# Projections of a two-layer trunk: one fp32 matmul per step in place of three fp32r matmuls of split operands

## The chip, the cores and the metric

The program runs on one core of a Trainium2 chip. The metric is the device time of one execution in microseconds (us). Engines are named as in the profile: PE is the matrix engine (TensorE), PEld its weight loads, DVE the vector engine, ACT the scalar engine, POOL GpSimd, SP the engine whose queue issues most DMAs.

## The reference

Two layers act on 576 tokens (512 of a prompt, 8 times 8 of samples) of width 1024. Each layer is a mixer, an output projection with a residual layer norm, and a feed-forward block with a second layer norm:

```python
def conv_ffn(x, buf, w_up, conv_w, conv_b, w_down):
    u, new_buf = causal_dwconv(x @ w_up, buf, conv_w, conv_b)
    gate, val = jnp.split(u, 2, axis=-1)
    return (jax.nn.gelu(gate) * val) @ w_down, new_buf

def trunk(x, ...):
    for layer in range(DEPTH):
        mix, ... = even_mixer(x, ...) if layer % 2 == 0 else odd_mixer(x, ...)
        x = layer_norm(ALPHA * x + mix, ...)       # mix ends in "@ w_out"
        f, fb = conv_ffn(x, ...)
        x = layer_norm(ALPHA * x + f, ...)
```

Layer 0 has attention over pages of a cache and a gated linear recurrence, layer 1 has two kinds of state space recurrence. Everything is in float32. The change touches only the large products: `x @ w_in`, `mix @ w_out`, `x @ w_up` and `g @ w_down`.

## The kernel before

Activations lie transposed, features on the 128 partitions: `x` is 8 tiles (index k) of 128 x 576. A projection makes output tiles of 128 features (index m). One output tile takes the weights of all k (usually 8 blocks of 128 x 128, a DMA of 512 KB) and is made in two column halves of 288 tokens, each in a PSUM bank of its own.

To keep float32 accuracy with the fp32r type, `SplitWeights` cuts each weight chunk in two. SP loads it into one of two `w_raw` buffers (`load`, L653). ACT writes `w_high`, the fp32r rounding (`split_high`, L660), and DVE writes `w_low = w_raw - w_high` (`split_low`, L665). Each has three slots. The activations are split likewise into `x_high`/`x_low`, `cat_high`/`cat_low` (class `Split`, L704 and L708) or `g_high`/`g_low` in the feed-forward block (L1305, L1306, L1353, L1354). `multiply` then issues three matmuls for each k and column half: high by high (L686), the low activations by the high weights (L687), the high activations by the low weights (L688). A step below means one k and one column half, so three matmuls before.

`FinishX` ends a layer norm at the start of the stage that follows: DVE multiplies each k-tile by `rstd` (L730), ACT applies gain and bias twice, into `x_high` (L745) and into `x` (L746), and DVE forms `x_low` (L708). PE waits for `x_low` of k before the k-th step of the first output tile. `ProjectAndNorm` is an output projection with the residual and the layer norm. It holds fp32 matmuls of its own, which nothing changes: `sum_of` (L1137) multiplies fp32 `x` by a matrix of ones, two matmuls for each of 8 output tiles in each of 4 norms, 64 in all; L1150 does so with the squares. In the odd mixer, `products` (L619) is a further run of fp32 matmuls with 48 output columns, 16 in all, and L2296 is a run of fp32 sums.

The stages run one after another, each a block that begins and ends with a barrier. Each engine runs its own list in written order and waits on semaphores: SP's queue in each stage is weight loads with some small loads in between.

| stage | output tiles | k blocks | steps |
|---|---|---|---|
| even in-projection | 19 | 8 | 304 |
| mix0 (output projection, layer 0) | 8 | 8 | 128 |
| ffn up, twice | 44 | 8 | 704 each |
| ffn down, twice | 8 | 22 | 352 each |
| odd in-projection | 36 | 8 | 576 |
| mix1 (output projection, layer 1) | 8 | 12 | 192 |

That is 3312 steps and 9936 matmuls. In the in-projections PE also has small work between output tiles: in the even one gates (L910), a permutation (L918) and transposes (L935), in the odd one the steps of `OddDecays` at m = 6, 8, 10, 21 and 23, some of which wait for ACT or DVE (L1451, L1456, L1462).

Of the kernel before, what the change touches and what calls it, by code (L numbers as in the profile page):

```python
# [15 lines left out]
F32R = mybir.dt.float32r  # L16
# [4 lines left out]
P = 128  # L21
# [98 lines left out]
class Net:  # L120


    def __init__(self, nc, ctx, io):
# [6 lines left out]
        self.xh = self.xl = None  # L130
# [29 lines left out]
    def high(self, k):  # L160
        return self.xh[:, k, :]

    def low(self, k):
        return self.xl[:, k, :]
# [458 lines left out]
class SplitWeights:  # L623

    def __init__(self, net, st, slots, *sources):

        self.net, self.slots = net, slots  # L630
        self.chunks, self.tiles = [], []
        size = 0
        for w_dram, n_tiles, kt in sources:
            per = -(-kt // 8)
            n = -(-kt // per)
            size = max(size, n)
            for m in range(n_tiles):
                self.tiles.append((len(self.chunks), len(self.chunks) + per, kt))
                self.chunks += [(w_dram, m, k0, min(n, kt - k0)) for k0 in range(0, kt, n)]
        self.raws = 2  # L640
# [3 lines left out]
        self.landed = [net.sem(f"w_landed{i}") for i in range(self.raws)]  # L644
        self.high_done, self.low_done, self.used = net.sem("w_high_done"), net.sem("w_low_done"), net.sem("w_used")

    def load(self, sp, i):

        w_dram, m, k0, n = self.chunks[i]
        r = i % self.raws  # L650
# [4 lines left out]
    def split_high(self, act, i):  # L655
        s, r, n = i % self.slots, i % self.raws, self.chunks[i][3]
        act.wait_ge(self.landed[r], 16 * (i // self.raws + 1))
# [4 lines left out]
    def split_low(self, dve, i):  # L662
        s, r, n = i % self.slots, i % self.raws, self.chunks[i][3]
        dve.wait_ge(self.high_done, i + 1)
        dve.tensor_tensor(self.low[:, s, 0:n, :], self.raw[:, r, 0:n, :], self.high[:, s, 0:n, :].bitcast(F32), ALU.subtract).then_inc(self.low_done, 1)  # L665

    def ahead(self, m=None):

        lo, hi = (0, self.slots) if m is None else (self.slots + self.tiles[m][0], self.slots + self.tiles[m][1])
        return range(min(lo, len(self.chunks)), min(hi, len(self.chunks)))  # L670

    def multiply(self, pe, m, out_bank, high, low, ready=None):

        start, end, kt = self.tiles[m]
        for i in range(start, end):
            _, _, k0, n = self.chunks[i]
            s = i % self.slots
            pe.wait_ge(self.low_done, i + 1)
            for k in range(n):
                if ready is not None:  # L680
                    ready(pe, k0 + k)
                for a in range(2):
                    cols = slice(HT * a, HT * a + HT)
                    out = self.net.ps[:, out_bank + a, 0:HT]
                    first, last = k0 + k == 0, k0 + k == kt - 1
# [10 lines left out]
class Split:  # L696


    def __init__(self, net, src, high, low):
        self.src, self.high, self.low = src, high, low  # L700
        self.high_done, self.low_done = net.sem("x_high_done"), net.sem("x_low_done")

    def split_high(self, act, k):
        act.activation(self.high(k), self.src(k), ACT.Copy).then_inc(self.high_done, 1)  # L704

    def split_low(self, dve, k):
        dve.wait_ge(self.high_done, k + 1)
        dve.tensor_tensor(self.low(k), self.src(k), self.high(k).bitcast(F32), ALU.subtract).then_inc(self.low_done, 1)  # L708

    def ready(self, pe, k):  # L710
        pe.wait_ge(self.low_done, k + 1)


class FinishX:
# [3 lines left out]
    def __init__(self, net, st, norm=True):  # L718
        self.net, self.norm, self.splits = net, norm, st is not None
        if self.splits:  # L720
            net.xh = st.enter_context(net.buf("x_high", [P, KD, T], F32R))
            net.xl = st.enter_context(net.buf("x_low", [P, KD, T], F32R))
        self.split = Split(net, lambda k: net.x[:, k, :], lambda k: net.xh[:, k, :], lambda k: net.xl[:, k, :])
# [12 lines left out]
    def on_scalar(self, act):  # L736
        net = self.net
        for k in range(KD):
            if not self.norm:
                self.split.split_high(act, k)  # L740
                continue
            g, b = net.gb[:, 0, k:k + 1], net.gb[:, 1, k:k + 1]
            act.wait_ge(self.scaled, k + 1)
            if self.splits:
# [60 lines left out]
def even_project(net, cat, kv, gates, qT, kT, qTs, tails, hlast, wc, wv4, ce, c):  # L805
# [14 lines left out]
    with ExitStack() as st:  # L820
        sb = lambda n, s: st.enter_context(net.buf(n, s))
        wt = SplitWeights(net, st, 3, (io["w_even"], M, KD))
        fin = FinishX(net, st, norm=False)
# [27 lines left out]
        with nc.Block() as block:  # L851
            @block.sync
            def _(sp):
                for m in range(2):
# [4 lines left out]
                for m in range(2, M):  # L859
# [42 lines left out]
            def _(pe):  # L902
# [35 lines left out]
                for m in range(M + 2):  # L938
                    if m < M:
                        if m >= 2:  # L940
                            pe.wait_ge(copied, m - 1)
                        wt.multiply(pe, m, 2 * (m % 2), net.high, net.low, fin.ready if m == 0 else None)
# [11 lines left out]
            def _(act):  # L954
# [12 lines left out]
                wt.split_high(act, 0)  # L967
                fin.on_scalar(act)
                for i in wt.ahead()[1:]:
                    wt.split_high(act, i)  # L970
                act.wait_ge(small_landed, 80)
                act.wait_ge(halo, 1)
                for m in range(M + 2):
# [5 lines left out]
                    if m < M:  # L979
                        wt.product_out(act, m)  # L980
                        for i in wt.ahead(m):
                            wt.split_high(act, i)
# [36 lines left out]
            def _(dve):  # L1019
# [10 lines left out]
                wt.split_low(dve, 0)  # L1030
                fin.on_vector(dve)
                for i in wt.ahead()[1:]:
                    wt.split_low(dve, i)
# [4 lines left out]
                for m in range(M + 2):  # L1038
                    if m - 2 in ROPE:
                        rope_tile(ROPE.index(m - 2))  # L1040
                    if m < M:
                        for i in wt.ahead(m):
                            wt.split_low(dve, i)
# [71 lines left out]
class ProjectAndNorm:  # L1115
# [3 lines left out]
    def __init__(self, net, wt, m0, high, low, ready, ln_name, layer, sq, mean):  # L1119
        self.net, self.wt, self.m0, self.high, self.low, self.ready = net, wt, m0, high, low, ready  # L1120
# [1370 lines left out]
```

## Time and profile before

| | |
|---|---|
| time, median of 3 runs | 2167.81 us (2161.57 to 2179.69) |
| span of the profiled execution | 2151.5 us |
| PE busy | 1927.7 us, 90% |
| PEld busy | 1745.7 us, 81% |
| DVE busy | 1031.1 us, 48% |
| ACT busy | 669.4 us, 31% |
| POOL busy | 240.4 us, 11% |
| mean DMA rate | 71 GB/s |
| mean granted PE clock | 0.917 of full speed |

The span goes from the first to the last instruction in the trace; the time of a run has what lies around it too. Matmuls are pipelined and their ends are modelled, so a matmul's listed length is longer than the distance to the next start. That distance is what a stream of matmuls costs.

### The profile page before, as it was taken

Reading aid. Unit: us, or ns where it says so; the run is one execution under the profiler, and the core shown is the slowest. Engines: PE = TensorE matmul, PEld = TensorE weight load, DVE = VectorE, ACT = ScalarE, POOL = GpSimd, SP = SyncE. Lnnn points to the kernel's source line nnn. Section 1 sums busy time; section 2 is a strip of 40 time slices with the busy share of each in tenths; the row PEclk is TensorE's granted clock in tenths of the full one; section 3 lists DMA queues with packets and bytes.
Section 4 is the critical chain, followed back from the end, with each engine's and each line's share of the span. In section 5 each row is a group of like instructions: output and inputs, shape, how many; then the busy total and the mean of one; then the engine's idle time right before and its main releaser. Section 6 shows DMA issues by size and latency. Waiting matters only on the chain. (4 is left out here: it accounts for less than half of the span.)

```text
span 2151.5 us, 31716 instructions
## 1 busy us (share of the span) xinstructions
PE 1927.7 (90%) x13190; PEld 1745.7 (81%) x13190; DVE 1031.1 (48%) x1718; ACT 669.4 (31%) x1288; POOL 240.4 (11%) x388
## 2 busy tenths in 40 slices
PE   6997998896999999996998969788779699999996
PEld 6996666595999999986798958555478699999995
DVE  5563753235666662226463233336652566665223
ACT  2642442224333332115353220111121533333112
POOL 0010000000222220000100010123000122221000
PEclk9996999798999999998999977668789899999998
DMA  4201620011222222213112230100221222222221
GB/s 170 69 32 46 218 83 2 21 60 59 89 79 83 85 77 81 81 35 101 60 60 79 79 121 1 44 1 0 89 81 37 88 79 86 82 80 83 81 76 58
DMA packets 50321, 152.42 MB, mean 71 GB/s; under 512 B 7282, under 2 KB 16946, under 8 KB 49410
## 3 DMA queue, kind: packets, MB, share of 16 engines
q1 hardware_dynamic: 50178, 150.40, 21.6%
q8 instruction: 104, 1.70, 0.3%
q14 instruction: 39, 0.32, 0.0%
HBM read 138.12 MB, written 16.39 MB: 72 GB/s over the span
## 5 line engine op out<-in xcount | busy, mean ns | idle before, releaser
L686 PE MATMUL ps<-x_high,w_high 128*128 128x288 f32 x2288 | 689.8, 301 | 73.9 <-DVE x_low L708 72.6
L687 PE MATMUL ps<-x_low,w_high 128*128 128x288 f32 x2288 | 681.9, 298 | 0.0
L688 PE MATMUL ps<-x_high,w_low 128*128 128x288 f32 x2288 | 679.5, 297 | 0.0
L686 PEld LDWEIGHTS ps<-x_high,w_high 128*128 128x128 f32 x2288 | 435.6, 190 | 81.7 <-issue 51.0
L665 DVE TENSOR_TENSOR w_low<-w_raw,w_high 128x1024 fp32r<-128x1024 f32 (+1 forms) x215 | 253.5, 1182 | 441.0 <-ACT w_high L660 440.9
L688 PEld LDWEIGHTS ps<-x_high,w_low 128*128 128x128 f32 x2288 | 437.6, 191 | 0.0
L687 PEld LDWEIGHTS ps<-x_low,w_high 128*128 128x128 f32 x2288 | 436.6, 191 | 0.3
L660 ACT ACTIVATE w_high<-w_raw 128x1024 fp32r<-128x1024 f32 (+1 forms) x215 | 221.4, 1032 | 529.6 <-PE ps L688 458.9
L686 PE MATMUL ps<-g_high,w_high 128*128 128x288 f32 x704 | 211.1, 300 | 1.7 <-ACT ub L771 1.7
L687 PE MATMUL ps<-g_low,w_high 128*128 128x288 f32 x704 | 207.7, 295 | 0.0
L688 PE MATMUL ps<-g_high,w_low 128*128 128x288 f32 x704 | 206.9, 294 | 0.0
L769 ACT ACTIVATE ub<-ps 128x288 f32<-128x288 f32 x100 | 41.0, 410 | 342.4 <-PE ps L688 342.2
L1338 DVE TENSOR_SCALAR uc<-ub,ffn_par 128x592 f32<-128x592 f32 x88 | 51.9, 590 | 190.3 <-ACT ub L771 190.3
L686 PEld LDWEIGHTS ps<-g_high,w_high 128*128 128x128 f32 x704 | 131.9, 187 | 2.8 <-ACT ub L771 2.2
L687 PEld LDWEIGHTS ps<-g_low,w_high 128*128 128x128 f32 x704 | 132.2, 188 | 0.6
L688 PEld LDWEIGHTS ps<-g_high,w_low 128*128 128x128 f32 x704 | 132.6, 188 | 0.0
L686 PE MATMUL ps<-cat_high,w_high 128*128 128x288 f32 x320 | 99.5, 311 | 22.6 <-DVE cat_low L708 22.6
L1284 POOL COPY ub<-ffn_tails 128x16 f32<-128x16 f32 x88 | 95.5, 1087 | 160.3 <-DVE uc L1340 147.7
L687 PE MATMUL ps<-cat_low,w_high 128*128 128x288 f32 x320 | 96.1, 300 | 0.0
L688 PE MATMUL ps<-cat_high,w_low 128*128 128x288 f32 x320 | 95.6, 299 | 0.0
L686 PEld LDWEIGHTS ps<-cat_high,w_high 128*128 128x128 f32 x320 | 61.7, 193 | 24.8 <-issue 14.5
L1340 DVE SCALAR_TENSOR_TENSOR uc<-ub,ffn_par,uc 128x592 f32<-128x592 f32 x88 | 73.6, 836 | 3.2
(399 smaller groups left out, 2485.6 us busy)
## 6 DMA issues: line engine op xcount, KB each, us to landing
w_raw<-in_w_up SPq DMA_DIRECT2D x88, 512.0 KB, 3.6
w_raw<-in_w_odd SPq DMA_DIRECT2D x36, 512.0 KB, 3.3
w_raw<-in_w_down SPq DMA_DIRECT2D x32, 512.0 KB, 3.6
w_raw<-in_w_even SPq DMA_DIRECT2D x19, 512.0 KB, 3.4
ptok<-in_cache_tok SPq DMA_DIRECT2D x32, 192.0 KB, 2.4
w_raw<-in_w_down SPq DMA_DIRECT2D x16, 384.0 KB, 3.1
w_raw<-in_w_mix SPq DMA_DIRECT2D x16, 384.0 KB, 3.1
w_raw<-in_w_mix SPq DMA_DIRECT2D x8, 512.0 KB, 3.6
```

What stands on the lines that cost most here:

```text
L660: act.activation(self.high[:, s, 0:n, :], self.raw[:, r, 0:n, :], ACT.Copy).then_inc(self.high_done, 1)
L665: dve.tensor_tensor(self.low[:, s, 0:n, :], self.raw[:, r, 0:n, :], self.high[:, s, 0:n, :].bitcast(F32), ALU.subtract).then_inc(self.low_ ...
L686: pe.matmul(out, self.high[:, s, k, :], high(k0 + k)[:, cols], start=first, stop=False)
L687: pe.matmul(out, self.high[:, s, k, :], low(k0 + k)[:, cols], start=False, stop=False)
L688: mm = pe.matmul(out, self.low[:, s, k, :], high(k0 + k)[:, cols], start=False, stop=last)
L769: act.activation(p_tok[:, 0:HT], net.ps[:, b, 0:HT], ACT.Copy)
L1284: pool.tensor_copy(conv_parts(ub[:, m % 2, :], 3)[2], hist[:, m]).then_inc(halo, 1)
L1338: link(dve.tensor_scalar(y[:, 0:N], x[:, 0:N], par[:, m, 0:1], par[:, m, 3:4], ALU.mult, ALU.add))
L1340: dve.scalar_tensor_tensor(y[:, 0:N], x[:, 2:2 + N], par[:, m, 2:3], y[:, 0:N], ALU.mult, ALU.add).then_inc(conved, 1)
```

## The change

`Weights` takes the place of `SplitWeights`: raw fp32 chunks in 8 slots (10 in the feed-forward block), and one matmul of fp32 weights by fp32 activations for each step. The classes and calls that made the high and low parts go, on ACT and DVE. `multiply` waits for the landing of the chunk and a load waits for the slot's last use. PE's wait for the first tile is for `x` itself (`x_done`), for `normed` in mix1, and for `made` in the feed-forward block, whose product is written straight into `g`. In the even stage three weight loads stand ahead of the small loads in place of two.

```diff
-        self.raw = st.enter_context(net.buf("w_raw", [P, self.raws, size, P]))
-        self.high = st.enter_context(net.buf("w_high", [P, slots, size, P], F32R))
-        self.low = st.enter_context(net.buf("w_low", [P, slots, size, P], F32R))
+        self.w = st.enter_context(net.buf("w", [P, slots, size, P]))
...
-        if i >= self.raws:
-            sp.wait_ge(self.low_done, i - self.raws + 1)
-        sp.dma_start(self.raw[:, r, 0:n, :], w_dram[m, :, k0:k0 + n, :]).then_inc(self.landed[r], 16)
...
         if i >= self.slots:
-            act.wait_ge(self.used, i - self.slots + 1)
-        act.activation(self.high[:, s, 0:n, :], self.raw[:, r, 0:n, :], ACT.Copy).then_inc(self.high_done, 1)
...
-        dve.tensor_tensor(self.low[:, s, 0:n, :], self.raw[:, r, 0:n, :], self.high[:, s, 0:n, :].bitcast(F32), ALU.subtract).then_inc(self.low_done, 1)
...
+            sp.wait_ge(self.used, i - self.slots + 1)
+        sp.dma_start(self.w[:, s, 0:n, :], w_dram[m, :, k0:k0 + n, :]).then_inc(self.landed[s], 16)
...
-            pe.wait_ge(self.low_done, i + 1)
+            pe.wait_ge(self.landed[s], 16 * (i // self.slots + 1))
...
-                    pe.matmul(out, self.high[:, s, k, :], high(k0 + k)[:, cols], start=first, stop=False)
-                    pe.matmul(out, self.high[:, s, k, :], low(k0 + k)[:, cols], start=False, stop=False)
-                    mm = pe.matmul(out, self.low[:, s, k, :], high(k0 + k)[:, cols], start=False, stop=last)
+                    mm = pe.matmul(self.net.ps[:, out_bank + a, 0:HT], self.w[:, s, k, :], x(k0 + k)[:, cols], start=(k0 + k == 0), stop=(k0 + k == kt - 1))
...
-        for k in range(KD + 2):
-            if k < KD and self.norm:
-                dve.tensor_tensor(net.x[:, k, :], net.x[:, k, :], net.rstd[:], ALU.mult).then_inc(self.scaled, 1)
-            if k >= 2 and self.splits:
-                if self.norm:
-                    dve.wait_ge(self.x_done, k - 1)
-                self.split.split_low(dve, k - 2)
+        for k in range(KD):
+            dve.tensor_tensor(net.x[:, k, :], net.x[:, k, :], net.rstd[:], ALU.mult).then_inc(self.scaled, 1)
...
-            if self.splits:
-                act.activation(net.xh[:, k, :], net.x[:, k, :], ACT.Identity, bias=b, scale=g).then_inc(self.split.high_done, 1)
...
-        self.split.ready(pe, k)
+        pe.wait_ge(self.x_done, k + 1)
...
-                for m in range(2):
+                for m in range(3):
                     wt.load(sp, m)
...
-                        dve.tensor_tensor(u, u, uc[:, (2 * i + 1) % 4, 0:N], ALU.mult).then_inc(made, 1)
...
-                        dve.tensor_tensor(gl[:, i, 0:TP], gp, gh[:, i, 0:TP].bitcast(F32), ALU.subtract)
-                        dve.tensor_tensor(tok3(gl[:, i, :]), gs, tok3(gh[:, i, :]).bitcast(F32), ALU.subtract).then_inc(g_low, 1)
...
+                        dve.tensor_tensor(g[:, i, 0:TP], gp, vp, ALU.mult)
+                        dve.tensor_tensor(tok3(g[:, i, :]), gs, vs, ALU.mult).then_inc(made, 1)
```

On SP at the start of the even stage, the rows before are these (`w_raw` and `w` are weight chunks, the rest small inputs of the recurrence and the rotary tables):

```order
L653 DMA w_raw<-in_w_even 128x1024 x2
L857 DMA small<-in_lru_small 128x32
L857 DMA hist<-in_lru_hist 128x96
L857 DMA h_28<-in_lru_h 128x32
L857 DMA wg<-in_lru_wg 128x1024
L857 DMA rope<-in_rope_consts 128x1280
L858 DMA ce<-in_cmp_w 128x8
L653 DMA w_raw<-in_w_even 128x1024 x17
```

and of the change:

```order
L643 DMA w<-in_w_even 128x1024 x3
L793 DMA small<-in_lru_small 128x32
L793 DMA hist<-in_lru_hist 128x96
L793 DMA h_24<-in_lru_h 128x32
L793 DMA wg<-in_lru_wg 128x1024
L793 DMA rope<-in_rope_consts 128x1280
L794 DMA ce<-in_cmp_w 128x8
L643 DMA w<-in_w_even 128x1024 x16
```

One weight chunk moved ahead of the six small loads; all the others keep their order.

On ACT the same stage began with the weight and activation splits, ahead of the first copy out of PSUM (`hx<-ps`):

```order
L660 ACT_TABLE_LOAD
L660 ACTIVATE w_high<-w_raw 128x1024
L704 ACTIVATE x_high<-x 128x576 x8
L660 ACTIVATE w_high<-w_raw 128x1024 x3
L769 ACTIVATE hx<-ps 128x288
L770 ACTIVATE hx<-ps 128x224
L771 ACTIVATE hx<-ps 128x8x8
L660 ACTIVATE w_high<-w_raw 128x1024
```

and in the change it begins with the copy:

```order
L706 ACT_TABLE_LOAD
L706 ACTIVATE hx<-ps 128x288
L707 ACTIVATE hx<-ps 128x224
L708 ACTIVATE hx<-ps 128x8x8
L706 ACTIVATE hx<-ps 128x288
L707 ACTIVATE hx<-ps 128x224
L708 ACTIVATE hx<-ps 128x8x8
```

The splits of twelve tiles are gone from ACT's list, and the table load moved to the first copy.

## Rows read from the trace of the kernel before

**Rows 1.** The page: span, and busy time with share and instructions.
```profile
span 2151.5 us, 31716 instructions
PE 1927.7 (90%) x13190; PEld 1745.7 (81%) x13190; DVE 1031.1 (48%) x1718; ACT 669.4 (31%) x1288; POOL 240.4 (11%) x388
```
**Rows 2.** Busy times by stretch: PE, PEld, DVE, ACT, POOL, clock, DMA share, GB/s.
```profile
600.00:700.00 100.00, 100.00 (x752) 100.00 (x751) 63.48 (x86) 35.95 (x87) 27.39 (x46) 1.00 0.28 85
```
**Rows 3.** Timeline of PE inside ffn up: start us, us, instruction; 45 matmuls apart.
```profile
599.88 0.30 PE L686 MATMUL ps<-x_high,w_high 128*128 128x288 f32 x1
...
605.88 0.29 PE L686 MATMUL ps<-x_high,w_high 128*128 128x288 f32 x1
```
**Rows 4.** Groups by line on PE: count | busy us, mean ns | idle before, releasers.
```profile
L686 PE MATMUL ps<-x_high,w_high 128*128 128x288 f32 x2288 | 689.8, 301 | 73.9 <-DVE x_low L708 72.6 <-DVE w_low L665 1.1 <-ACT zt L1645 0.2
L686 PE MATMUL ps<-g_high,w_high 128*128 128x288 f32 x704 | 211.1, 300 | 1.7 <-ACT ub L771 1.7
L686 PE MATMUL ps<-cat_high,w_high 128*128 128x288 f32 x320 | 99.5, 311 | 22.6 <-DVE cat_low L708 22.6
L1137 PE MATMUL ps<-x,ones_t 128*128 128x288 f32 x128 | 36.2, 409 | 0.0
```
**Rows 5.** Timeline of PE at two runs of fp32 matmuls.
```profile
447.69 1.13 PE L1137 MATMUL ps<-x,ones_t 128*128 128x288 f32 x4
...
1029.99 7.96 PE L619 MATMUL ps<-x,w 128*48 128x288 f32 x32
```
**Rows 6.** Busy times by stretch as rows 2: two runs of fp32 matmuls.
```profile
1546.00:1550.00 4.00, 4.00 (x9) 2.85 (x10) 3.93 (x6) 1.56 (x3) 0.00 (x0) 0.50 0.91 393
1551.00:1557.00 6.00, 5.15 (x20) 2.97 (x19) 4.76 (x7) 3.14 (x5) 0.00 (x0) 1.00 0.42 178
1030.00:1037.70 7.70, 7.70 (x33) 3.84 (x32) 4.71 (x8) 2.38 (x6) 1.39 (x2) 1.00 0.23 72
```
**Rows 7.** Timeline: first weight split, then the second output tile's start; ffn up, even, mix0, mix1.
```profile
515.03 1.06 ACT L660 ACTIVATE w_high<-w_raw 128x1024 fp32r<-128x1024 f32 x1 [8.68 <-DMA w_raw<-in_w_up]
...
532.58 0.40 PE L686 MATMUL ps<-x_high,w_high 128*128 128x288 f32 x1 [0.36 <-DVE w_low L665]
...
17.27 1.06 ACT L660 ACTIVATE w_high<-w_raw 128x1024 fp32r<-128x1024 f32 x1 [2.32 <-DMA w_raw<-in_w_even]
...
28.70 0.30 PE L686 MATMUL ps<-x_high,w_high 128*128 128x288 f32 x1
...
429.52 1.06 ACT L660 ACTIVATE w_high<-w_raw 128x1024 fp32r<-128x1024 f32 x1 [4.10 <-DMA w_raw<-in_w_mix]
...
441.29 0.30 PE L686 MATMUL ps<-cat_high,w_high 128*128 128x288 f32 x1
...
1567.06 0.84 ACT L660 ACTIVATE w_high<-w_raw 128x768 fp32r<-128x768 f32 x1 [7.67 <-DMA w_raw<-in_w_mix]
...
1584.56 0.30 PE L686 MATMUL ps<-cat_high,w_high 128*128 128x288 f32 x1
```
**Rows 8.** Timeline: ACT and DVE on the first k-tiles of ffn up's input.
```profile
517.26 2.09 DVE L730 TENSOR_TENSOR x<-x,rstd 128x576 f32<-128x576 f32 x3
...
518.82 0.85 ACT L746 ACTIVATE x<-x,ln_gb 128x576 f32<-128x576 f32 x1
```
**Rows 9.** Waits of PE: total us, times, longest; odd stage after 1000 us, even stage.
```profile
PE ps L1456 <- issue: 3.6, 1, 3.6
PE ps L1462 <- ACT DL L1498: 3.0, 1, 3.0
PE ps L1451 <- ACT cat L1475: 2.6, 1, 2.6
PE ps L1451 <- ACT cat L1470: 2.5, 1, 2.5
...
PE ps L918 <- ACT cat L993: 2.5, 2, 1.3
```
**Rows 10.** Busy times by stretch, as rows 2: odd stage after its waits.
```profile
1072.50:1082.60 10.10, 9.95 (x32) 8.34 (x33) 4.51 (x7) 1.33 (x6) 1.14 (x1) 0.50 0.18 59
```

More of the change, by code:

```diff
@@ L620, in products @@
     return mm
-class SplitWeights:
+class Weights:
     def __init__(self, net, st, slots, *sources):
@@ L693, in product_out, with __init__ @@
         eng.wait_ge(self.used, self.tiles[m][1])
[L696 to L711, printed above, removed]
-class FinishX:
-    def __init__(self, net, st, norm=True):
-        self.net, self.norm, self.splits = net, norm, st is not None
-        if self.splits:
-            net.xh = st.enter_context(net.buf("x_high", [P, KD, T], F32R))
-            net.xl = st.enter_context(net.buf("x_low", [P, KD, T], F32R))
-        self.split = Split(net, lambda k: net.x[:, k, :], lambda k: net.xh[:, k, :], lambda k: net.xl[:, k, :])
+class FinishX:
+    def __init__(self, net):
+        self.net = net
         self.scaled, self.x_done = net.sem("x_scaled"), net.sem("x_done")
@@ L858, in _ @@
                 sp.dma_start(ce[:], io["cmp_w"]).then_inc(cmp_landed, 16)
-                for m in range(2, M):
+                for m in range(3, M):
                     wt.load(sp, m)
@@ L1154, in on_scalar @@
         net = self.net
-        for m in range(KD):
-            for i in self.wt.ahead(self.m0 + m):
-                self.wt.split_high(act, i)
         for k in range(KD):
@@ L1168, in on_vector @@
         for m in range(KD):
-            for i in self.wt.ahead(self.m0 + m):
-                self.wt.split_low(dve, i)
             self.wt.product_out(dve, self.m0 + m)
@@ L1187, in mix_and_norm, with ready @@
     with ExitStack() as st:
-        cat_high, cat_low = (st.enter_context(net.buf(n, [P, kt, T], F32R)) for n in ("cat_high", "cat_low"))
-        high, low = lambda k: cat_high[:, k, :], lambda k: cat_low[:, k, :]
-        parts = Split(net, lambda k: cat[:, k, :], high, low)
-        wt = SplitWeights(net, st, 3, (net.io[f"w_mix{layer}"], KD, kt))
+        wt = Weights(net, st, 8, (net.io[f"w_mix{layer}"], KD, kt))
         sq, mean = st.enter_context(net.buf("sq", [P, 2, T])), st.enter_context(net.buf("mean", [P, T]))
-        proj = ProjectAndNorm(net, wt, 0, high, low, parts.ready, "ln_mix", layer, sq, mean[:])
         normed = net.sem("normed")
-        def chunk_ks(i):
-            _, m, k0, n = wt.chunks[i]
-            return range(k0, k0 + n) if m == 0 else ()
+        def ready(pe, k):
+            if norm_w is not None and k < 8:
+                pe.wait_ge(normed, k + 1)
+        proj = ProjectAndNorm(net, wt, 0, lambda k: cat[:, k, :], ready, "ln_mix", layer, sq, mean[:])
         with nc.Block() as block:
@@ L1214, in _ @@
             def _(act):
-                for i in wt.ahead():
-                    wt.split_high(act, i)
-                    for k in chunk_ks(i):
-                        if norm_w is not None and k < 8:
-                            act.wait_ge(normed, k + 1)
-                        parts.split_high(act, k)
                 proj.on_scalar(act)
@@ L1224, in _ @@
             def _(dve):
-                def norm(k):
-                    if norm_w is not None and k < 8:
+                if norm_w is not None:
+                    for k in range(8):
                         dve.scalar_tensor_tensor(cat[:, k, :], cat[:, k, :], norm_w[:, k:k + 1], net.rstd[:], ALU.mult, ALU.mult).then_inc(normed, 1)
-                norm(0)
-                for i in wt.ahead():
-                    wt.split_low(dve, i)
-                    for k in chunk_ks(i):
-                        norm(k + 1)
-                        parts.split_low(dve, k)
                 proj.on_vector(dve)
@@ L1261, in _ @@
                 def _(sp):
-                    for i in range(wt.raws):
+                    for i in range(2):
                         wt.load(sp, i)
@@ L1265, in _ @@
                     sp.dma_start(tails[:], io["ffn_hist"][layer]).then_inc(small_landed, 16)
-                    for i in range(wt.raws, len(wt.chunks)):
+                    for i in range(2, len(wt.chunks)):
                         wt.load(sp, i)
@@ L1569, in _ @@
                 loads = ((par, "ssd_conv_par"), (hist, "ssd_hist"), (cpk, "odd_consts"), (small, "odd_small"), (w48, "w_odd48"))
-                for m in range(wt.raws):
+                for m in range(2):
                     wt.load(sp, m)
@@ L1574, in _ @@
                 decays.load(sp)
-                for m in range(wt.raws, M):
+                for m in range(2, M):
                     wt.load(sp, m)
```

121 lines of the change are left out of this document (24 added, 97 removed).

## The prediction

> **What bounds the kernel now.** Read the busy times first [rows 1]: PE has 90% of the span, DVE 48%, ACT 31%. A share over stages of different kinds proves little, so the next view is one stretch inside a projection, by stage and clock [rows 2]. From 600 to 700 us, in ffn up, PE is busy for the whole 100 us at a granted clock of 1.00 with 752 matmuls, while DVE, which does the low parts of the splits there, has 63 and ACT 36. The reader is to see that the splits are hidden: nothing but PE sets the pace. The timeline gives that pace exactly: 45 matmuls, 15 steps, go by between 599.88 and 605.88 us [rows 3], so 0.400 us a step, 0.133 us a matmul. A tile of 16 steps takes 6.40 us.
>
> Third, the groups by line, with the idle time ahead of them [rows 4]. The three kinds of step add up to 2288 + 704 + 320 = 3312. PE's idle time ahead of them is 73.9 + 1.7 + 22.6 = 98 us, and nearly all of it ends on `x_low` or `cat_low`, that is at stage starts. So there are two questions: what a step costs as one fp32 matmul, and how much of the idle time at stage starts is the splits' doing.
>
> **A step as one fp32 matmul.** The kernel already has such matmuls with the same 128 rows and 288 columns. `sum_of` is issued 64 times by the program, but its line has 128 records [rows 4]: each fp32 matmul is carried out as two. Four records, two matmuls of the program, take 1.13 us to the end of the last, whose length is about 0.41 us [rows 4, 5]; starts are (1.13 - 0.41)/3 = 0.24 us apart. The run at L619 (16 matmuls in the program, 32 records, each k with other weights) gives (7.96 - 0.41)/31 = 0.244 us [rows 5]. I take 0.2425 us a record, so 0.485 us a step. It is the same at both lines, so the weights' change from step to step adds nothing.
>
> That is 0.085 us more than the three matmuls it replaces: the two records are each 1.8 times an fp32r matmul, and only one matmul in three is saved by count. The bounds are 0.48 (the pair at L1137) and 0.488 (L619).
>
> The Trainium skill, Perfetto Trace Analysis, section Engine Utilization, puts TensorE's output rate for FP32_LOW_HIGH at half of the normal one. Read as the price of a whole fp32 matmul it would make a step cost about one record, 0.24 us, and the change a gain; by rows 4 and 5 that half rate holds for each record, and there are two of them. The reading stays below as a rival.
>
> **Does the clock hold in a stream of them?** In the fp32 sums at L2296 the granted clock is 0.50 (1.2 GHz) from 1546 to 1550 us, after PE had waited, and 1.00 (2.4 GHz) from 1551, with fp32 matmuls alone on PE; in the run at L619 it stays at 1.00 for 7.7 us [rows 6]. So such a stream both raises the clock and keeps it.
>
> **First tiles of the stages.** Where a stage starts, PE has waited and its clock is at the low level for at least the 4 us seen at L2296 [rows 6]; I take 4.2. At 1.2 GHz a step costs 0.96, so 4.4 steps go by in that time, and a tile of 16 takes 4.2 + 11.6 x 0.485 = 9.8 us, one of 24 takes 13.7. After the change the first tile can begin when its weights have landed, which is when ACT's first split begins now [rows 7], if the activations keep up. In the feed-forward block and the odd stage they do: DVE no longer waits for the weight split before it scales `x`, and begins some 3 us before the weights land; a k-tile then takes 0.70 on DVE and 0.85 on ACT [rows 8], while PE needs two steps, 1.94 us at the low clock and 0.97 at the full one. So the second tile begins
>
> - in ffn up at 515.0 + 9.8 = 524.9 in place of 532.6: 7.7 us earlier [rows 7]. The odd stage and the second ffn have the same pattern: three times 7.7 = 23.1.
> - in the even stage at 27.1 in place of 28.7, 1.6 earlier; in mix0 at 439.4 in place of 441.3, 1.9 earlier; in mix1 at 1580.8 in place of 1584.6, 3.8 earlier [rows 7].
>
> Together -30.4 us, with these first 5 x 16 + 24 = 104 steps already at their new price.
>
> **The other steps.** 3312 - 104 = 3208 steps at +0.085 = +272.7 us. Nothing hides this, since PE never idles there [rows 2].
>
> **Waits inside the in-projections.** In the odd stage PE waits four times for ACT or DVE, 11.7 us in all [rows 9]. Each time ACT's list had a weight split of 1.06 us [rows 7] ahead of the work waited for, which goes: -4.2 us. The rest of that chain starts only when the tile ahead is done, so longer tiles don't cover it. In the even stage PE's two waits at L918, 2.5 us in all and at most 1.3 [rows 9], are for copies of a tile that are made while the next one runs: 16 x 0.085 = 1.4 us more cover each, and a split less, so -2.5 us.
>
> **Edits at nothing.** The product in the feed-forward block is written in two pieces in place of one, and the splits of `g` go: off PE's path, since the down projection uses the last `g` only some 20 steps after it starts, and DVE has over a third of its time free [rows 2]. In the even stage one more chunk goes ahead of the small loads: they land some 3 us later, but the first copy out of PSUM, which waits for them, has the second tile (7.8 us) to be done in, and PE needs its bank only after that. Weight loads run far ahead with 8 to 10 slots; a tile's 512 KB in 7.8 us is less than now in 6.4 us, when the whole core moved 85 GB/s [rows 2] against 393 in another stretch [rows 6]. What becomes late next is nothing but PE itself.
>
> **Sum.** +272.7 - 30.4 - 4.2 - 2.5 = +235.6 us on a span of 2151.5 [rows 1]: 2387.1. The median of the runs shown is 2167.8, 16.3 above that span; with the same distance the time is 2403 us, 10.8% slower.
>
> **Rivals.**
>
> 1. *A step costs one record's time, 0.2425 us.* Then the other steps change by 3208 x (0.2425 - 0.400) = -505 us, first tiles by -56, waits by -7: about 1600 us, faster. It turns at a step of 0.41 us, where 3208 steps would just use up the 38 us that are won elsewhere. For it: only that the program has one matmul where it had three. Against it: 128 records for 64 matmuls, and their spacing [rows 4, 5]. Chance 0.03, of which 0.01 for a step near the turning point. It is what the half rate in the Trainium skill's Perfetto Trace Analysis would mean.
> 2. *The starts give nothing.* Eight to ten loads are issued at once, and the first chunk could land later because they share the DMA engines. At 3 us a stage or more, and with a longer time at the low clock, the 30 us go: 2433 us. Against it: a queue's first loads are issued first, and the second tile's chunk has 9.8 us. Chance 0.08.
> 3. *The low clock in the odd stage goes too.* After the wait at L1451 the clock is at 0.50 for 10.1 us [rows 10], at which PE loses half of that, 5 us; the other three waits have shorter stretches like it, so 4 x 5 = 20 us bounds the loss. With waits shorter by 1.06 us each some of it may go; I take half: 2393 us. Chance 0.08.
> 4. *The clock does not hold in long streams of fp32 matmuls.* At the low level a step is 0.97 us: some 3900 us. Rows 6 speak against it over 7.7 us, not over 280. Chance 0.02.
>
> My forecast keeps 0.79. The range covers it with rivals 2 and 3, the bounds of a step (0.480 to 0.488 by 3208, -16 and +10 us), and the spread of the runs of before (-6 and +12 us): 2380 to 2433. A difference of 1% is about what this measurement can tell from none. Only rival 1 ends elsewhere: faster 0.02, same 0.01, slower 0.97.
>
> **What would show it.** In the profile after: two records a step, 6624 in all at the projections' line, 0.2425 us apart; a tile of ffn up every 7.76 us at clock 1.00; the second tile of ffn up 9.8 us after the first weights land in place of 532.6 - 515.0 = 17.6 [rows 7]; PE's share well above 90%, DVE and ACT far below 48% and 31%. Wrong would be another spacing of the records, a clock below 1.00 inside ffn up, or PE waiting for `w` to land.

## The result and the profile after

| | before | after | ratio, 95% interval |
|---|---|---|---|
| first comparison (4 runs each) | 2164.69 us (2157.31 to 2179.69) | 2392.56 us (2379.19 to 2416.87) | 1.1023 (1.0942 to 1.1103) |
| second comparison (11 and 6 runs) | 2153.03 us (2143.32 to 2169.86) | 2392.0 us (2375.33 to 2404.12) | 1.1091 (1.1044 to 1.1139) |

The ratios and intervals, here and below, are on record for the fast runs alone (without the 2416.87 us of the first comparison) and are not the quotients of the medians beside them. The change makes the kernel 10 to 11% slower, as forecast (2403 us, range 2380 to 2433). The execution that was profiled took 2416.87 us, the longest of its comparison; where the time went is shown below, in a stage that nothing changes.

The page of the changed kernel, first the span and busy times (answering to [rows 1]), then the groups of steps and the two DMA issues (median us from issue to landing last):

```profile
span 2415.1 us, 24228 instructions
PE 2237.6 (93%) x9878; PEld 1689.0 (70%) x9878; DVE 724.0 (30%) x1407; ACT 401.0 (17%) x933; POOL 163.0 (7%) x388
...
L657 PE MATMUL ps<-x,w 128*128 128x288 f32 x4576 | 1127.0, 409 | 48.5 <-DMA w<-in_w_up 20.9
L657 PE MATMUL ps<-g,w 128*128 128x288 f32 x1408 | 343.9, 406 | 1.7 <-ACT ub L708 1.7
...
L657 PE MATMUL ps<-cat,w 128*128 128x288 f32 x640 | 163.0, 416 | 14.2 <-DMA w<-in_w_mix 14.2
...
w<-in_w_up SPq DMA_DIRECT2D x88, 512.0 KB, 3.6
...
w<-in_w_mix SPq DMA_DIRECT2D x8, 512.0 KB, 7.2
```

Three things are to be seen. The three kinds of step have 4576 + 1408 + 640 = 6624 records where the program has 3312 matmuls: two records each. The idle time ahead of the steps, 98 us in [rows 4], is 64 us, and it now ends on the weights' landing (20.9 us in the two ffn up, 17.8 in the even stage, 9.8 in the odd one, 14.2 in the output projections) where it ended on `x_low` and `cat_low`. And the work of DVE and ACT has fallen by 307 and 268 us, while the span has grown by 264: most of it was hidden work.

One stretch of the changed kernel's ffn up, as in [rows 2] (PE, PEld, DVE, ACT, POOL, clock, DMA share, GB/s):

```profile
700.00:800.00 100.00, 100.00 (x414) 78.32 (x414) 32.94 (x51) 14.15 (x46) 13.03 (x39) 1.00 0.22 66
```

PE is full here as before, at the high clock level, with 414 records in 100 us, those at the edges included. The pace itself is in the timeline, by the copy of each finished output tile out of PSUM:

```profile
570.80 1.81 PE L657 MATMUL ps<-x,w 128*128 128x288 f32 x3 [10.42 <-DMA w<-in_w_up]
...
580.77 0.41 ACT L706 ACTIVATE ub<-ps 128x288 f32<-128x288 f32 x1 [6.65 <-PE ps L657]
...
588.48 0.41 ACT L706 ACTIVATE ub<-ps 128x288 f32<-128x288 f32 x1 [6.93 <-PE ps L657]
...
596.24 0.41 ACT L706 ACTIVATE ub<-ps 128x288 f32<-128x288 f32 x1 [6.98 <-PE ps L657]
```

A tile takes 596.24 - 588.48 = 7.76 us, so 0.485 us a step, against 6.40 before. The first tile's copy begins 10.0 us after the weights land. Before it was 17.3: the split of the landed weights began at 515.03 [rows 7], and the copy stands in the trace of before at

```profile
532.31 0.41 ACT L769 ACTIVATE ub<-ps 128x288 f32<-128x288 f32 x1
```

**Where the time went.** The two profiles, cut at the last step of each stage (attention and recurrences end where the first weights of the output projection behind them have landed), beside what the prediction gives for the same stretch:

| stretch | before | after | measured | predicted |
|---|---|---|---|---|
| even in-projection | 165.3 | 185.7 | +20.4 | +20.4 |
| attention (unchanged code) | 264.2 | 290.6 | +26.4 | 0 |
| mix0 | 62.2 | 70.7 | +8.6 | +7.6 |
| norm and ffn up 0 | 316.1 | 366.8 | +50.8 | +50.8 |
| ffn down 0 | 147.7 | 177.7 | +30.0 | +29.9 |
| norm and odd in-projection | 304.5 | 331.7 | +27.2 | +35.7 |
| recurrences (unchanged code) | 307.1 | 313.9 | +6.8 | 0 |
| mix1 | 90.3 | 101.1 | +10.8 | +10.5 |
| norm and ffn up 1 | 318.0 | 368.8 | +50.9 | +50.8 |
| ffn down 1 | 147.7 | 177.7 | +30.0 | +29.9 |
| tail | 28.5 | 30.2 | +1.7 | 0 |

The changed stretches add up to +228.7 us where +235.6 was predicted, and seven of the eight are within 1.1 us. Two rows of the table stand out: the odd in-projection, 8.5 us less than predicted, and attention, 26 us more in code that is the same.

**The odd stage.** PE's waits there in the changed kernel (total us, times, longest), answering to [rows 9]:

```profile
PE ps L1322 <- ACT cat L1346: 1.6, 1, 1.6
PE ps L1322 <- ACT cat L1341: 1.4, 1, 1.4
PE ps L1327 <- issue: 1.2, 1, 1.2
...
PE ps L1333 <- ACT DL L1369: 0.5, 1, 0.5
```

The four waits were 2.5, 2.6, 3.6 and 3.0 us, 11.7 in all, and are 4.7: 7.0 less where 4.2 was predicted. The first two lost 1.0 and 1.1 us, the split's 1.06. The other two lost 2.4 and 2.5, and ACT's timeline shows why. Before, around the work that PE's wait at L1462 is for:

```profile
1169.35 1.06 ACT L660 ACTIVATE w_high<-w_raw 128x1024 fp32r<-128x1024 f32 x1 [4.80 <-PE ps L688]
1170.42 1.28 ACT L1498 ACT_TABLE_LOAD   x1
1171.72 0.33 ACT L1498 ACTIVATE DL<-ps 128x192 f32<-128x192 f32 x1
```

and after:

```profile
1313.02 1.28 ACT L1369 ACT_TABLE_LOAD   x1
1320.11 0.33 ACT L1369 ACTIVATE DL<-ps 128x192 f32<-128x192 f32 x1 [5.81 <-PE ps L657]
```

The list of ACT holds a table load of 1.28 us between the split and the copy. The split had waited for PE's tile, so the table load came after the tile too. Without the split, the table load follows the previous copy and is done 5.8 us before the tile is. The work at L1495 that the wait at L1456 is for has such a load behind such a split too, at 1151.71 us before, and in the change its load (1297.31) ends 4.0 us before the tile. What left PE's path is 1.06 + 1.28 = 2.34 us, twice. The Trainium skill, ScalarE: Activation LUTs, section What ACT_TABLE_LOAD costs, gives 1283 ns for the load, with which the rows agree, and about 1380 ns of drain beside it; here the load starts 0.01 us behind the split and the copy 0.02 us behind the load, so no such drain stands in this chain.

The clock is the rest. The stretches behind the four waits in the changed kernel, columns as above:

```profile
1192.40:1195.80 3.40, 3.40 (x8) 2.30 (x8) 2.20 (x5) 0.00 (x0) 0.21 (x1) 0.50 0.00 0
1212.90:1219.60 6.70, 6.70 (x15) 4.37 (x14) 2.61 (x5) 0.00 (x0) 0.21 (x1) 0.50 0.01 4
1302.00:1306.00 4.00, 2.80 (x12) 1.83 (x11) 0.35 (x1) 2.62 (x3) 0.00 (x0) 1.00 0.39 135
1320.00:1324.00 4.00, 3.49 (x26) 2.92 (x26) 0.47 (x2) 2.27 (x3) 0.00 (x0) 1.00 0.45 131
```

and those behind the last two waits before (the one behind the second wait is [rows 10]):

```profile
1154.40:1157.70 3.30, 3.30 (x13) 2.87 (x13) 0.00 (x0) 1.24 (x2) 0.00 (x0) 0.50 0.36 137
1171.50:1178.20 6.70, 6.01 (x34) 6.00 (x34) 0.16 (x1) 2.47 (x4) 0.00 (x0) 0.50 0.22 81
```

Behind the waits of 1.2 and 0.5 us the clock does not fall. Between the stage's first and last step PE spends 28.6 us at the low level before and 14.5 after; at half speed that is worth 7.0 us. With the 2.8 us more of waits it makes 9.8, against the 8.5 us that are to be explained; 7.0 is too much by a little, since PE was not busy for all of the low stretches (6.01 of 6.70 us behind the last wait).

**Attention.** This view is the stretch from the last even step to the first step of mix0, first before, then after:

```profile
165.50:432.00 266.50, 235.29 (x1724) 164.36 (x1722) 120.19 (x408) 88.21 (x254) 0.00 (x0) 0.86 0.24 74
```
```profile
186.00:476.00 290.00, 261.99 (x1724) 180.18 (x1722) 118.78 (x406) 86.76 (x250) 0.00 (x0) 0.77 0.22 68
```

The matmuls are the same 1724 and the work of DVE and ACT is as long, but PE is busy 27 us longer at a mean clock of 0.77 in place of 0.86. How far this is bound to the change is taken up behind the runs.

### The profile page after: what moved, and what is told of

It reads as the page before. It is cut to its first block and busy times, and to the rows that moved or that the text cites. A ratio compares the mean times of both kernels' runs of the same rounds, so it can differ in the third digit from the quotient of the medians.

```text
span 2415.1 us, 24228 instructions
## 1 busy us (share of the span) xinstructions
PE 2237.6 (93%) x9878; PEld 1689.0 (70%) x9878; DVE 724.0 (30%) x1407; ACT 401.0 (17%) x933; POOL 163.0 (7%) x388
## 3 DMA queue, kind: packets, MB, share of 16 engines
q8 instruction: 78, 1.28, 0.2%
## 5 line engine op out<-in xcount | busy, mean ns | idle before, releaser
L657 PE MATMUL ps<-x,w 128*128 128x288 f32 x4576 | 1127.0, 409 | 48.5 <-DMA w<-in_w_up 20.9
L657 PEld LDWEIGHTS ps<-x,w 128*128 128x128 f32 x4576 | 875.8, 192 | 294.6 <-DMA w<-in_w_up 21.8
L657 PE MATMUL ps<-g,w 128*128 128x288 f32 x1408 | 343.9, 406 | 1.7 <-ACT ub L708 1.7
L657 PEld LDWEIGHTS ps<-g,w 128*128 128x128 f32 x1408 | 267.4, 190 | 76.3 <-ACT ub L708 2.6
L657 PE MATMUL ps<-cat,w 128*128 128x288 f32 x640 | 163.0, 416 | 14.2 <-DMA w<-in_w_mix 14.2
L657 PEld LDWEIGHTS ps<-cat,w 128*128 128x128 f32 x640 | 124.8, 195 | 50.2 <-DMA w<-in_w_mix 14.9
L1225 DVE SCALAR_TENSOR_TENSOR uc<-ub,ffn_par,uc 128x592 f32<-128x592 f32 x88 | 73.5, 835 | 3.2
L1224 DVE SCALAR_TENSOR_TENSOR uc<-ub,ffn_par,uc 128x592 f32<-128x592 f32 x88 | 73.5, 835 | 3.1
L1082 ACT ACTIVATE ub<-x 128x576 f32<-128x576 f32 x16 | 10.8, 683 | 368.3 <-DVE x L1094 360.1
L313 PE MATMUL ps<-diag,probs 128*128 128x128 f32 x320 | 59.1, 319 | 1.7 <-DVE diag L375 1.7
L304 PE MATMUL ps<-kT,qT 64*128 64x128 f32 (+3 forms) x128 | 58.1, 549 | 0.9 <-PEq L217 0.9
L1183 POOL COPY ub<-ffn_tails 128x16 f32<-128x16 f32 x88 | 33.3, 380 | 162.4 <-DVE uc L1225 147.6
L1082 ACT ACTIVATE sq<-x 128x576 f32<-128x576 f32 x16 | 10.9, 684 | 198.3 <-DVE x L1094 193.1
```

The costliest lines, as they stand in the source:

```text
L304: pe.matmul(net.ps[:, S[u % 3], 0:n], qT[64 * h:64 * h + 64, j, P * qt:P * qt + P], kT[64 * h:64 * h + 64, br, 0:n], start=True, stop=True ...
L313: mm = pe.matmul(net.ps[:, TURNED[u % 2], P * k:P * k + P], probs[:, u % 3, P * k:P * k + P], diag[:, u % 3, :], start=True, stop=True)
L657: mm = pe.matmul(self.net.ps[:, out_bank + a, 0:HT], self.w[:, s, k, :], x(k0 + k)[:, cols], start=(k0 + k == 0), stop=(k0 + k == kt - 1))
L1183: pool.tensor_copy(conv_parts(ub[:, m % 2, :], 3)[2], hist[:, m]).then_inc(halo, 1)
L1224: link(dve.scalar_tensor_tensor(y[:, 0:N], x[:, 1:1 + N], par[:, m, 1:2], y[:, 0:N], ALU.mult, ALU.add))
L1225: dve.scalar_tensor_tensor(y[:, 0:N], x[:, 2:2 + N], par[:, m, 2:3], y[:, 0:N], ALU.mult, ALU.add).then_inc(conved, 1)
```

## Experiments

The theory is the prediction's own: a step costs 0.485 us against 0.400, nothing hides the difference, and the splits cost only at stage starts and in a few waits. The rivals left by the result are that the 229 us come from something else that the change did (its waits, its loads), and, for the odd stage, that the waits fell because tiles are longer, not because of ACT's order. All stage figures are taken from the profiles by the same cuts as in the table. A stage figure is good to some 2 us: from the last step of an output projection to the landing of the first weights of ffn up, the one profile of before has 23.3 us in layer 0 and 25.2 in layer 1.

### The fp32 step alone, all splits kept

The kernel before, with every split and wait, and one fp32 matmul of the high parts for each step; the products of the low parts are left out.

```diff
-                    pe.matmul(out, self.high[:, s, k, :], high(k0 + k)[:, cols], start=first, stop=False)
-                    pe.matmul(out, self.high[:, s, k, :], low(k0 + k)[:, cols], start=False, stop=False)
-                    mm = pe.matmul(out, self.low[:, s, k, :], high(k0 + k)[:, cols], start=False, stop=last)
+                    mm = pe.matmul(out, self.high[:, s, k, :].bitcast(F32), high(k0 + k)[:, cols].bitcast(F32), start=first, stop=last)
```

> The kernel before with all its splits, loads and waits, but each step is one fp32 matmul of the high parts read as fp32 (the low parts are left out of the products). It has the new price of a step without the new starts. Theory: 3208 steps at +0.085 us = +273, and the starts stay: the second tile of ffn up begins 17.6 to 18 us after the first weights land, since x_low sets the pace there, with +4 in the even stage and the mixers; so about +276 us on the span of before outside the attention stretch, against +235 for the change. Rival (starts give nothing): as the change, +235. Rival (fp32 price depends on the weights or on the splits beside it): tiles of ffn up not 7.76 us apart.

Measured: 2447.13 us in the one run, and +276.0 us in the changed stretches, as expected. Waits of its PE over the whole span, and the start of ffn up:

```profile
PE ps L686 <- DVE x_low L706: 70.1, 10, 20.9
...
PE ps L1454 <- issue: 3.6, 1, 3.6
PE ps L1460 <- ACT DL L1496: 3.0, 1, 3.0
```
```profile
562.96 1.06 ACT L660 ACTIVATE w_high<-w_raw 128x1024 fp32r<-128x1024 f32 x1 [8.98 <-DMA w_raw<-in_w_up]
...
580.40 0.41 ACT L767 ACTIVATE ub<-ps 128x288 f32<-128x288 f32 x1 [0.28 <-issue]
```

The starts are those of before: 70.1 us of PE waiting for `x_low`, and 17.4 us from the landed weights to the first copy in ffn up. So the matmul alone costs 276 us, 0.083 for each of 3312 steps, and what the change wins by dropping the splits is 276.0 - 228.7 = 47.3 us: 22.3 in the odd stage, 9.5 and 6.0 in the feed-forward blocks, 4.5 in mix1, 3.2 in the even stage, 1.9 in mix0. The waits of the odd stage are still 3.6, 3.0, 2.6 and 2.5 us although its tiles are longer, so longer tiles do not shorten them.

### Raw weights for the first tile only

The other half alone: the kernel before, with the first output tile of ffn up, the odd stage and both output projections made by fp32 matmuls of raw weights and activations, and splits for all other tiles. The even stage is as before.

```diff
+        if m == 0 and self.direct:
+            for i, (_, _, k0, n) in enumerate(self.direct):
+                pe.wait_ge(self.landed0[i], 16)
...
+                        mm = pe.matmul(self.net.ps[:, out_bank + a, 0:HT], self.w0[:, i, k, :], src(k0 + k)[:, cols], start=(k0 + k == 0), stop=(k0 + k == kt - 1))
...
+                fin.on_scalar(act)
                 wt.split_high(act, 0)
-                fin.on_scalar(act)
+                fin.high_parts(act)
```

> The kernel before, with the first output tile of ffn up, the odd in-projection, mix0 and mix1 made by single fp32 matmuls of raw weights and activations, and all other tiles by three fp32r matmuls of split operands; the splits of the activations follow while the first tile runs. Theory (a step costs 0.485 us as fp32 and 0.400 as three fp32r, and the first tile alone is held up by the splits): the second tile begins 9.8 us after the first weights land in ffn up and odd in place of 17.6, mix0 gains 1.9 and mix1 3.8 us, all else as before: some 29 us less than before, a ratio of 0.987. Rival 1 (the starts give nothing, the splits are only late by a tile): the second tile waits for its own splits, and the gain is under 10 us. Rival 2 (the fp32 price alone decides): these four kinds of first tile cost 1.4 us more each, no gain.

Measured: 2124.58 us against 2160.78, ratio 0.9864 (0.9818 to 0.9909). In the profile the changed stretches and the starts of both output projections are 28.8 us shorter, where some 29 were expected. The first tile of ffn up in PE's timeline:

```profile
527.06 9.68 PE L709 MATMUL ps<-x,w_raw 128*128 128x288 f32 x32 [10.45 <-DMA w_raw<-in_w_up]
536.36 0.51 PE L723 MATMUL ps<-x_high,w_high 128*128 128x288 f32 x1
```

The second tile begins 9.3 us after the weights land, where it was 17.6 [rows 7]. The gain of the starts is real, and it does not need the slow step in the other tiles.

### Two of the three matmuls

The kernel before without the third matmul of each step, so without the product with the low parts of the weights.

```diff
-                    pe.matmul(out, self.high[:, s, k, :], low(k0 + k)[:, cols], start=False, stop=False)
-                    mm = pe.matmul(out, self.low[:, s, k, :], high(k0 + k)[:, cols], start=False, stop=last)
+                    mm = pe.matmul(out, self.high[:, s, k, :], low(k0 + k)[:, cols], start=False, stop=last)
```

> The kernel before with all splits, loads and waits, but without the third matmul of each step (high activations by low weights left out). Theory (PE alone sets the pace, the splits are hidden): a step costs 0.267 us, a tile of ffn up 4.27 us in place of 6.40; DVE has 4.1 us of work for a tile there, so it just still fits; about 3208 x 0.133 = 428 us less, a span near 1725. If DVE's chain takes over, tiles of ffn up are 4.3 to 5 us apart and those of ffn down still 22 x 2 x 0.267 + 0.97 = 12.7. Rival (the splits bound the tiles): tiles stay near 6.4 us.

Measured: 1792.53 us; the changed stretches are 380.6 us shorter, where the theory asked for 428. In ffn up the pace is what two matmuls cost, 4.30 us a tile (32 x 0.133 = 4.27), but the even stage won only 11.1 us in place of about 38. Busy times of that kernel in ffn up and in the even stage:

```profile
580.00:680.00 100.00, 100.00 (x746) 100.00 (x746) 95.57 (x128) 55.05 (x128) 40.33 (x71) 1.00 0.40 124
...
20.80:154.30 133.50, 112.83 (x688) 104.87 (x689) 91.76 (x135) 70.81 (x100) 19.15 (x34) 0.90 0.22 71
```

and PE's longest waits in the even stage:

```profile
PE ps L917 <- ACT cat L992: 6.8, 2, 3.4
PE ps L909 <- ACT rg L1003: 5.4, 1, 5.4
PE ps L909 <- DVE xc L1060: 4.9, 1, 4.9
PE ps L934 <- ACT kv L964: 3.1, 1, 3.1
```

The expectation was missed by 47 us, 27 of them in the even stage and 15 in the odd one, and the miss says how far PE is the bound. In ffn up PE is still full, but DVE is at 95.6%: it is the next bound, and close. In the even stage the waits for ACT and DVE take over at once: the four above come to 20 us, and PE's clock, which did not fall in this stage before, has a mean of 0.90. In the direction of the change, to longer steps, none of this bites.

### Two weight slots in place of eight and ten

The changed kernel with as little prefetch as the one before had of raw weights, and two loads ahead of the small ones in the even stage.

```diff
-        wt = Weights(net, st, 8, (io["w_even"], M, KD))
+        wt = Weights(net, st, 2, (io["w_even"], M, KD))
...
-                for m in range(3):
+                for m in range(2):
                     wt.load(sp, m)
...
```

> The changed kernel with two weight slots in place of 8 and 10, and two weight loads ahead of the small loads in the even stage as before. Theory (a chunk lands 3.6 us after its issue, a chunk of 16 steps keeps PE for 7.76 us): every tile as in the changed kernel, within 2 us outside the attention stretch. Rival (the deep prefetch carries the starts, or loads compete): PE waits for w beyond the first landing of each stage, 3 us or more a stage.

Measured: 2391.71 us in the one run; the changed stretches differ from those of the changed kernel by 1.4 us. The expected 2 us for every part outside attention were missed in two places: ffn up 1 is 2.2 us shorter, and the recurrences, whose code nothing changes, are 11.2 us shorter. PE's wait for the first weights of ffn up:

```profile
PE ps L657 <- DMA w<-in_w_up: 20.8, 2, 10.6
```

With eight to ten loads at once it was 20.9 in the page of the changed kernel. So the many early loads do not delay the first one, and the depth of the prefetch is worth nothing here: the rival in which loads crowd each other out falls.

### The odd stage's order alone

The kernel before, with the splits of the odd stage put behind the decays' work in the lists of ACT and DVE; nothing else.

```diff
-                    for i in wt.ahead(m):
-                        wt.split_high(act, i)
                     if m:
                         decays.on_scalar(act, m - 1)
+                    for i in wt.ahead(m):
+                        wt.split_high(act, i)
...
+                    decays.on_vector(dve, m)
                     for i in wt.ahead(m):
                         wt.split_low(dve, i)
...
```

> The kernel before with one change of order in the odd in-projection: on ACT and DVE the split of the next weight chunk stands behind the work of the decays in each tile in place of ahead of it; all steps stay three fp32r matmuls. Theory (in the change PE's waits in the odd stage fell from 11.7 to 4.7 us because ACT's weight split no longer stands ahead of the work waited for, together with the table load behind it, not because the tiles are longer): the four waits fall to about 4.7 us here too, and the odd stage from first to last step takes 7 us less (267 in place of 274.1), up to 14 less if the low-clock stretches behind the waits shrink as in the change. Rival (the longer fp32 tiles covered the waits): waits stay at 11.7 us and the stage at 274.

PE's waits, and the copy that the last of them is for, in ACT's timeline:

```profile
PE ps L686 <- DVE w_low L665: 3.4, 4, 2.4
...
PE ps L1451 <- ACT cat L1475: 1.6, 1, 1.6
...
PE ps L1451 <- ACT cat L1470: 1.4, 1, 1.4
...
PE ps L1456 <- issue: 1.2, 1, 1.2
...
PE ps L1462 <- ACT DL L1498: 0.5, 1, 0.5
```
```profile
1170.97 1.28 ACT L1498 ACT_TABLE_LOAD   x1
1175.67 0.33 ACT L1498 ACTIVATE DL<-ps 128x192 f32<-128x192 f32 x1 [3.42 <-PE ps L688]
1175.90 1.05 ACT L660 ACTIVATE w_high<-w_raw 128x1024 fp32r<-128x1024 f32 x1
```

The four waits are those of the changed kernel to the tenth, with short tiles and all splits in place. The odd stage from first to last step takes 262.1 us in place of 274.1, of which 7.0 are the waits; the low clock is down from 28.6 to 11.8 us, worth 8.4. The two make 15.4 where 12.0 were measured, and most of the rest is in the first row above: a wait of 2.4 us that before did not have, at 1135.0 us, for a split of weights that DVE begins only at 1133.63, behind the decays' work. The order in the two lists is shown to be the cause of the shorter waits. That it is ACT's order that shortens them is read from the rows, since both lists were changed at once; DVE's order brought the new wait. The whole took 2160.79 us, with 282.6 us of attention in place of 267.3, so the 12 us cannot be read from this one time.

### Both gains without the fp32 steps, and the change once more

The first-tile kernel with the odd order of the last one:

> First tiles by fp32 matmuls as in e1_first_tile_fp32, with the order of the odd stage of e5_odd_order. Theory (the two gains lie at different places): some 7 to 14 us less than e1, 36 to 43 less than the kernel before outside the attention and recurrence stretches, a ratio of 0.981 to 0.983. Rival (the weight splits are late in the odd stage when they stand last): no gain over 0.986.

and the changed kernel itself, to see its unchanged stages a second time:

> The changed kernel once more, to place it beside the two others on one chip and to have a second profile. Theory: ratio 1.105 (+228 us in the changed stages), each changed stage within 2 us of the first profile; the attention stretch, whose code nothing changes, differs from profile to profile by 10 us or more with the length of its stretches at the low clock. Rival (the change itself lengthens the attention stretch): it takes 290 us from the last step of the even stage to the first of mix0 again.

Measured, side by side: 2117.81 us for the first, ratio 0.9844 (0.9802 to 0.9887), and 2392.0 for the changed kernel, 1.1091 (1.1044 to 1.1139). The first is the fastest of the kernels that leave no product out, 1.6% ahead of the one before and 11.5% ahead of the change; in its profile (span 2109.1 us) the changed stretches and starts are some 35 us shorter, where 36 to 43 were expected, and the ratio lies above the expected 0.981 to 0.983: this kernel too has the new wait for a split of weights in the odd stage (2.3 us), so a part of what its rival named came true. That the odd order adds to the first tile is seen only in the profile (35.4 against 28.8 us): the ratios of the two kernels, 0.9864 and 0.9844, lie within each other's intervals.

The second profile of the change repeats the first in the changed stretches, +233.9 us against +235.0, both with the output projections cut at their first step. Attention was expected to differ between the two by 10 us or more; that was missed, and the rival's 290 us stood there again. Attention, in the same view as above, for the first-tile kernel with the odd order, for the change with two slots, and for the change again:

```profile
166.00:430.00 264.00, 235.22 (x1725) 164.43 (x1723) 121.40 (x411) 89.47 (x257) 0.00 (x0) 0.87 0.24 75
```
```profile
186.00:464.00 278.00, 248.94 (x1727) 172.79 (x1725) 118.31 (x406) 86.08 (x250) 0.00 (x0) 0.81 0.23 71
```
```profile
186.00:476.40 290.40, 262.10 (x1725) 180.25 (x1722) 118.70 (x406) 86.64 (x250) 0.00 (x0) 0.77 0.22 68
```

## Why the prediction held, and where it did not

1. **Price of a step: right.** Two records of 0.2425 us for each fp32 matmul, 6624 in all, and 7.76 us a tile. The feed-forward stages came out at +50.8, +30.0, +50.9 and +30.0 against +50.8 and +29.9. The kernel that changes the step alone gives +276.0; 3312 x 0.085 is 281.5. It was readable beforehand, because the kernel had fp32 matmuls of the same shape in it and their line had twice as many records as the program had instructions [rows 4, 5]. (In the rival of one record, the 38 us won elsewhere are 37.1 by the terms of the sum, which moves nothing.) The rows show 0.485 / 0.133 = 3.6 fp32r matmuls for a step. The Trainium skill, FP8 and Floating Point Precision, section TensorE Precision Notes, says that true fp32 takes four passes through the array. If an fp32r matmul is taken for one pass, which no run here shows, the 3.6 are nearer to four than to the 1.8 of one record.
2. **The clock: right.** 1.00 through ffn up, in [rows 6] for 7.7 us and now for the whole tile stream.
3. **Starts: right in size.** First tile of ffn up 10.0 us from landed weights to its copy in place of 17.3; the first-tile kernel wins 28.8 us by it (it leaves the even stage out, 1.6 of the 30.4). The second tile began 9.8 us after the landing in ffn up 0, 10.0 in the odd stage and 10.2 in ffn up 1, where 9.8 was forecast and 17.6 measured before. In mix0 it was 10.9, since PE was at the low level for the first 6.0 us where 4.2 were taken: that is the 1.0 us by which mix0 missed. The rival in which the starts give nothing fell: the first weights of ffn up 0, the odd stage and ffn up 1 landed 23.6, 24.8 and 25.3 us after the last step before them, against 23.3, 24.8 and 25.2 in the kernel before.
4. **Waits of the odd stage: mis-sized.** The term was -4.2 us, four splits of 1.06. The step that failed is "The rest of that chain starts only when the tile ahead is done": the table load, which stood in that rest, depends on no tile. Waits fell by 7.0. The rival of the low clock, given 0.08 and half of 20 us, came true in part beside the forecast: 14 us less at the low level, worth 7. The rival's bound of 20 us was too wide: the four stretches before have 23.9 us together, worth 12. The longer fall of the waits and the clock come to 9.8 us, a little over the 8.5 us by which this stage beat its forecast.
5. **Work called free: right.** Nothing on DVE, ACT or SP became late; the first-written `g`, the even stage's small loads and the prefetch cost nothing that shows (+20.4 us in the even stage, as forecast). The margin for the last `g` was larger than stated: 22 blocks of two halves each put its first use 42 steps behind the start, not 20.
6. **From span to time: right by luck.** The 16.3 us between the span and the median of before were carried over as if they lay around the span. They do not: on record a run is 1.7 to 2.3 us longer than its own span (2416.87 and 2415.1, 2404.12 and 2402.3). The 16.3 us were the distance of a quick execution to the runs of the first comparison; in the second, the median of before, 2153.03, lies 1.5 us above that span. So the step came to adding the change to a median, which is what was wanted, for another reason. The sum of 235.6 on a median of 2153 to 2165 is 2389 to 2400, and 2392 was measured.

What stays open: whether the change itself lengthens attention. Both of its profiles have some 290.6 us there, but the same program with two slots has 278.1, and the kernels that keep the splits have 264 to 283 (295 with two matmuls a step). The runs speak against it. In the second comparison the shortest run of the change is 232 us above the shortest of before and the longest 234 us above the longest, little more than the 228.7 us of the changed stretches, and both profiled executions of the change were the longest of their comparison. So the two profiles may have caught long executions; no trace of a short one of the change is on record.

## What to carry to other kernels

An fp32 matmul that replaces three reduced ones saves nothing if it is carried out as two slow records: look for one of the same kind in the trace, divide its records by the program's instructions, and take the distance of starts, not the listed length. Splits that run under a full PE are free as long as their engines fit into PE's time, so removing them pays only at the stage starts and in the waits, and these can be had alone, by making only the first tile the direct way and by putting what the other engine waits for ahead of work that nobody waits for yet; what is moved back can become late in its turn, as DVE's split did. When an instruction leaves an engine's list, follow what moves up behind it: a table load with no dependence may then run under someone else's wait.

## What the runs showed of the hardware

The attention stage, the same code in every kernel, took between 264.4 and 294.9 us in nine profiles (from the last even step to the first step of mix0, so some 3 us more than in the table in the kernel before), and its length goes with PE's time at the low clock level: 264.4 us with 70.6 at the low level, 267.3 with 73.6, 276.1 with 99.3, 278.1 with 103.5, 279.2 with 102.1, 282.6 with 109.7, 290.7 and 290.6 with 133.9 each in the two of the changed kernel, 294.9 with 140.7. So 70 us more at half clock go with 30 us more of length, and that is as much as the whole spread of the runs. PE is idle for 31 of the 266.5 us of this stage in the kernel before. The recurrences, just as unchanged, vary in the same way: from the last odd step to the first step of mix1 they took between 298.4 us, with 159.9 at the low level, and 318.5 us, with 207.0. A single profile therefore can't be set against a median without looking at these two stages first.
